# Attention scores as stacked full-array fp32r products

**Trace summary.** One profiled execution on the slowest core, in us unless ns is written; L12 is line 12 of the kernel. 1 busy time (PEld: TensorE's weight loads), 2 busy tenths in 40 slices (PEclk: granted clock), 3 DMA queues, 4 the chain that ended last, 5 costly groups with the idle time before them and its releaser, 6 DMA issues.

```text
span 2835.6 us, 50763 instructions
## 1 busy us (share of the span) xinstructions
PE 2776.1 (98%) x17620; PEld 2679.4 (94%) x17620; DVE 1236.4 (44%) x2799; ACT 927.3 (33%) x2337; POOL 1428.7 (50%) x2133
## 2 busy tenths in 40 slices
PE   7999999999999999999999999999999999999997
PEld 7999999999998999989899989998999899899996
DVE  5455354445337002663645174516541654500244
ACT  5435424433533113541422042304220432311343
POOL 3354345435437555566455645564556454455552
PEclk9999999999999999999999999999999999999997
DMA  5322122122124336872112111211121113333686
GB/s 179 108 77 70 59 78 78 42 76 78 59 81 159 99 98 192 265 234 61 50 46 68 51 38 53 65 55 40 51 61 59 38 46 109 125 98 99 197 257 211
DMA packets 370347, 277.17 MB, mean 98 GB/s; under 512 B 14441, under 2 KB 345514, under 8 KB 369066
## 3 DMA queue, kind: packets, MB, share of 16 engines
q1 hardware_dynamic: 310236, 185.37, 21.9%
q10 hardware_dynamic: 59942, 89.65, 9.3%
HBM read 217.19 MB, written 62.10 MB: 98 GB/s over the span
## 4 chain that ended last, share of the span: by engine, by line
PE 90%; DVE 4%; DMA 2%; ACT 1%; issue 1%; POOL 1%; ACTq 0%; POOLq 0%; DVEq 0%; SPq 0%
PE ps L565 55%; PE ps L666 21%; PE ps L604 3%; PE ps L736 3%; PE ps L762 2%; PE ps L749 2%; PE ps L652 2%; DVE xsp L1443 1%; PE ps L538 1%; DMA raw<-in_a_w_out 1%; DMA out_y_prompt<-stg 1%; DMA xp<-in_state_h 0%; ACT pt L1197 0%; DVE q L1677 0%; PE ps L851 0%
## 5 line engine op out<-in xcount | busy, mean ns | idle before, releaser
L565 PE MATMUL ps<-xsp,wsp 128*128 128x344 f32 (+2 forms) x10080 | 1642.3, 321 | 0.0
L565 PEld LDWEIGHTS ps<-xsp,wsp 128*128 128x128 f32 x10080 | 1586.0, 188 | 39.9 <-issue 37.8
L666 PE MATMUL ps<-xsp,wsp 128*128 128x320 f32 (+1 forms) x4032 | 647.7, 322 | 3.4 <-POOL wsp L484 3.3
L666 PEld LDWEIGHTS ps<-xsp,wsp 128*128 128x128 f32 x4032 | 640.8, 188 | 5.6 <-POOL wsp L484 3.4
L426 POOL CAST wsp<-raw 128x512 fp32r<-128x512 f32 x268 | 219.3, 818 | 627.3 <-PE ps L565 330.9
L431 POOL TENSOR_SCALAR raw<-raw,prm 128x128 f32<-128x128 f32 x640 | 235.0, 385 | 473.1 <-PE ps L565 447.6
L428 POOL TENSOR_TENSOR wsp<-raw,wsp 128x512 fp32r<-128x512 f32 x268 | 404.9, 1511 | 48.6 <-POOL wsp L426 48.6
L1542 DVE TENSOR_TENSOR acc<-acc,stg 128x640 f32<-128x640 f32 (+1 forms) x64 | 73.3, 1145 | 516.5 <-ACT stg L1079 257.8
L484 POOL TENSOR_TENSOR wsp<-raw,wsp 128x512 fp32r<-128x512 f32 x128 | 171.2, 1348 | 131.5 <-ACT wsp L1048 130.8
L930 ACT ACTIVATE raw<-raw,prm 128x128 f32<-128x128 f32 x496 | 153.4, 389 | 242.5 <-DMA raw<-in_a_w_in 141.2
L438 POOL TENSOR_TENSOR wsp<-raw,wsp 128x512 fp32r<-128x512 f32 x160 | 209.9, 1312 | 29.3 <-POOL wsp L435 29.3
(11 more groups left out here) (210 smaller groups left out, 2427.8 us busy)
## 6 DMA issues: line engine op xcount, KB each, us to landing
raw<-in_a_w_in SPq DMA_DIRECT2D x128, 256.0 KB, 2.8
raw<-in_a_w_out SPq DMA_DIRECT2D x128, 256.0 KB, 2.8
raw<-in_b_w_qg SPq DMA_DIRECT2D x128, 256.0 KB, 2.8
raw<-in_b_w_out SPq DMA_DIRECT2D x128, 256.0 KB, 2.7
o_t<-stg ACTq DMA_DIRECT2D x32, 320.0 KB, 2.3
xsp<-o_t ACTq DMA_DIRECT2D x16, 640.0 KB, 5.1
xsp<-x_t ACTq DMA_DIRECT2D x16, 640.0 KB, 7.0
x_t<-rc ACTq DMA_DIRECT2D x8, 1032.0 KB, 4.3
```

The source lines that it names most:

```text
L565: return pe.matmul(ps[:, b0 + g, 0:w], wsp[:, slots[j], wh, k, :], xsp[:, kk, xh, at:at + w], start=(j == 0 and k == 0 and n == 0), stop=( ...
L666: op = pe.matmul(ps[:, b0 + g, 0:w], wsp[:, j, wh, k, :], xsp[:, j * QK + k, xh, at:at + w], start=(j == 0 and k == 0 and n == 0), stop=(j ...
```

**Timings so far.**

| what | before |
|---|---|
| time, median of 3 runs | 2839.41 us (2838.73 to 2840.5) |
| the profiled execution | 2837.41 us, span 2835.6 us |
| TensorE busy | 2776.1 us, 98% |
| VectorE, ScalarE, GpSimd busy | 44%, 33%, 50% |
| score products (L736) in the chain that ended last | 3% |
| granted TensorE clock, mean | 0.988 of full speed |

**Computes.**

```python
def sink_attend(q, k, v, dist, valid, sinks, table):
    s = jnp.einsum('...qhgd,...khd->...hgqk', q, k).astype(jnp.float32) * (1.0 / math.sqrt(HEAD_DIM))
    s = s + rel_bias(dist, table)
    s = jnp.where(valid, s, NEG_INF)
    sk = sinks.astype(jnp.float32).reshape(N_KV_HEADS, GROUP, 1, 1)
    m = jnp.maximum(jnp.max(s, axis=-1, keepdims=True), sk)
    p = jnp.exp(s - m)
    p = p / (jnp.sum(p, axis=-1, keepdims=True) + jnp.exp(sk - m))
    o = jnp.einsum('...hgqk,...khd->...qhgd', p, v.astype(jnp.float32))
    return o.astype(q.dtype)
...
def swa_layer(x, k, v, k_past, v_past, g_pre, g_post, w_qg, sinks, w_out, table):
    B, T, _ = x.shape
    xn = rmsnorm(x, g_pre)
    q, gate = jnp.split(xn @ w_qg, 2, axis=-1)
    q = q.reshape(B, T, N_KV_HEADS, GROUP, HEAD_DIM)
...
        o = banded_attention(q, k, v, sinks, table)
...
    y = o.reshape(B, T, ATT_WIDTH) * jax.nn.silu(gate)
    return x + rmsnorm(y @ w_out, g_post)
```

**Change tried.** Queries and keys are split into high and low parts. `keh` and `kel` hold the high and the low keys of one head, twice, on rows 0 to 63 and 64 to 127. `qa` holds high and low query parts of the pair's first head stacked on 128 rows, `qb` low and high ones of the second. A block's scores are four products over 128 rows: each of `qa` and `qb` with `keh` and then `kel`. ScalarE copies the high parts of two blocks at a time, VectorE subtracts for the low ones. The first column group of an evicted query chunk is signalled by itself. `keh` and `kel` take the memory of `raw`; in the attention layer the weights land in the low half of their slot instead.

```diff
+    wland = sb("wland", [P, NQ, 2, QK, P], where=z)[:, :, 1]
+    keh = sb("keh", [P, SEQ], F32R, where=z)
+    kel = sb("kel", [P, SEQ], F32R, where=z)
-    k2 = sb("k2", [P, NT], where=z)
+    qa = sb("qa", [P, 4 * BLK], F32R, where=z)
+    qb = sb("qb", [P, 4 * BLK], F32R, where=z)
...
-                chunk(w, off, b + c * NQ)
+                for n in range(NQ):
+                    sp.wait_ge(S["w_used"], i * 40 + (c * NQ + n - NQ + Q_B + 1 + CREDIT))
+                    sp.dma_start(wland[:, n, :, :], w[:, n * QK:(n + 1) * QK, bass.ds(off, P)]).then_inc(RAW[n], 16)
...
+        sp.wait_ge(S["smp_pe"], 4 * (B_ITERS - 1) + 2)
         first_chunks(w_ob, W_O2, slice(0, NQ))
...
             pe.wait_ge(S["s_read"], n + 1)
-            if b == 0:
-                pe.wait_ge(S["psum_read"], i * NBC + Q_CHUNK[j] + C_B + 3)
-            e, lo = j // 2, max(b - 1, 0) * BLK
-            for hf in range(2):
-                keys, r = (k1 if hf == e else k2), slice(hf * HD, hf * HD + HD)
-                op = pe.matmul(ps[:, bank + hf, (BLK if b == 0 else 0):2 * BLK], q[r, j % 2, b * BLK:(b + 1) * BLK],
-                               keys[r, lo:(b + 1) * BLK], start=True, stop=True)
+            if b % 2 == 0:
+                pe.wait_ge(S["q_lo"], i * 16 + (j * 4 + b // 2 + 1))
+            if b == 0 and j in (0, 2):
+                pe.wait_ge(S["ke_lo"], i * 2 + (j // 2 + 1))
+            lo, ring = max(b - 1, 0) * BLK, slice(b % 4 * BLK, b % 4 * BLK + BLK)
+            for hf, queries in enumerate((qa, qb)):
+                for n, ke in enumerate((keh, kel)):
+                    op = pe.matmul(ps[:, bank + hf, (BLK if b == 0 else 0):2 * BLK], queries[:, ring], ke[:, lo:(b + 1) * BLK],
+                                   start=(n == 0), stop=(n == 1))
...
+        def query_high(i, j, p):
+
+            cols, ring = slice(p * 256, p * 256 + 256), slice(p % 2 * 256, p % 2 * 256 + 256)
+            scored = i * 32 + j * NBLK + 2 * p - 2
+            if p == 0:
+                act.wait_ge(S["q_head"], i * 4 + (j + 1))
+            if p == 1:
+                act.wait_ge(S["psum_read"], i * NBC + Q_CHUNK[j] + C_B + 3)
+            if scored > 0:
+                act.wait_ge(S["s_done"], scored)
+            act.activation(qa[0:HD, ring], q[0:HD, j % 2, cols], ACT.Copy)
+            act.activation(qb[HD:P, ring], q[HD:P, j % 2, cols], ACT.Copy).then_inc(S["q_hi"], 1)
...
+                    todo.append((ATT_AT[j] * 8 + max(p * 2 - 2, 0), 1.5 + 0.1 * p if p else 0.05, lambda j=j, p=p: query_high(i, j, p)))
...
+        def query_low(i, j, p):
+
+            cols, ring = slice(p * 256, p * 256 + 256), slice(p % 2 * 256, p % 2 * 256 + 256)
+            dve.wait_ge(S["q_hi"], i * 16 + (j * 4 + p + 1))
+            dve.tensor_tensor(qa[HD:P, ring], q[0:HD, j % 2, cols], qa[0:HD, ring].bitcast(F32), ALU.subtract)
+            dve.tensor_tensor(qb[0:HD, ring], q[HD:P, j % 2, cols], qb[HD:P, ring].bitcast(F32), ALU.subtract).then_inc(S["q_lo"], 1)
...
-                evac(cc, q[:, j % 2, :], c % 2, scale=0.125, last=S["psum_read"], cols=B_COLS)
+                evac(cc, q[:, j % 2, :], c % 2, scale=0.125, head=S["q_head"], last=S["psum_read"], cols=B_COLS)
                 dve.wait_ge(S["psum_read"], cc + 3)
+                query_low(i, j, 0)
...
+            todo += [(ATT_AT[j] * 8 + max(p * 2 - 2, 0), 4, lambda j=j, p=p: query_low(i, j, p)) for j in range(4) for p in (1, 2, 3)]
```

More of the change, by code:

```diff
@@ L97, in program @@
     land = xsp[:, :, :, :].bitcast(F32)
+    z = ExitStack()
+    wland = sb("wland", [P, NQ, 2, QK, P], where=z)[:, :, 1]
+    z.close()
     wsp = sb("wsp", [P, NQ, 2, QK, P], F32R)
+    z = ExitStack()
+    keh = sb("keh", [P, SEQ], F32R, where=z)
+    kel = sb("kel", [P, SEQ], F32R, where=z)
+    z.close()
     raw = sb("raw", [P, NQ, QK, P])
@@ L161, in program @@
     kcv = k1[:, 0:SEQ].rearrange("p (b n) -> p b n", n=P)
-    kst = k2[:, 0:SEQ].rearrange("p (b n) -> p b n", n=P)
+    kst = raw[:, 0:2].rearrange("p a b c -> p (a b) c")
     sp_, spT = kvo[0:HD, 0, :], kvo[:, 1, 0:HD]
@@ L181, in program @@
         "b_in1 v_turned v_hi v_lo kv_ready pt_lo o_low kv_out yb_out0 yb_out1 fin_ready fin_turned fin_sb fin_out0 "
-        "fin_out1 ys_out smp_k_in smp_v_in smp_b_in smp_q smp_pe smp_act smp_dve ones_ready b_used w_hi2 x1_hi x1_lo x1_acc").split()}
+        "fin_out1 ys_out smp_k_in smp_v_in smp_b_in smp_q smp_pe smp_act smp_dve ones_ready b_used w_hi2 x1_hi x1_lo x1_acc ke_hi ke_lo q_head q_hi q_lo").split()}
     LAND = [S[f"land_in{i}"] for i in range(NQ)]
@@ L352, in group @@
         def group(i, first):
-            b = i * 40 + W_B
             for c, (what, j) in enumerate(B_CHUNKS):
@@ L494, in group @@
                 for j in range(NQ):
-                    split(j, i * NBC + c + 1 + loads[j], i * 40 + c * NQ + j - NQ + Q_B, i * 40 + c * NQ + j + 1 + W_O1B,
-                          R_GKV if c < 2 else R_BPRE, j * QK, gained=i * 40 + c * NQ + j + 1)
-        with pool.Fori(0, B_ITERS) as i:
+                    n = i * 40 + (c * NQ + j + 1)
+                    hold(pool, RAW[j], (i * NBC + (c + 1 + loads[j])) * 16)
+                    hi, lo, w = wsp[:, j, 0], wsp[:, j, 1], wland[:, j]
+                    for k in range(QK):
+                        row = R_GKV if c < 2 else R_BPRE
+                        op = pool.tensor_scalar(w[:, k], w[:, k], prm[:, j * QK + k, row:row + 1], 1.0, ALU.mult, ALU.mult)
+                    op.then_inc(S["w_gained"], 1)
+                    hold(pool, S["w_gained"], n)
+                    for k in range(QK):
+                        op = pool.tensor_scalar(hi[:, k], w[:, k], 1.0, 1.0, ALU.mult, ALU.mult)
+                    op.then_inc(S["w_hi"], 1)
+                    hold(pool, S["w_hi"], n + W_O1B)
+                    pool.tensor_tensor(lo, w, hi.bitcast(F32), ALU.subtract).then_inc(S["w_split"], 1)
+        for j in range(NQ):
+            split(j, loads[j] + 1, j - NQ + Q_B, j + 1 + W_O1B, R_GKV, j * QK, gained=j + 1)
+        group(0, range(1, NBC))
+        with pool.Fori(1, B_ITERS) as i:
             group(i, range(NBC))
@@ L1161, in keys_values @@
         def keys_values(i):
-            act.wait_ge(S["psum_read"], i * NBC + C_B + 3)
-            act.activation(k2[0:HD, :], k1[HD:P, :], ACT.Copy)
-            act.activation(k2[HD:P, :], k1[0:HD, :], ACT.Copy)
             act.wait_ge(S["v_turned"], i + 1)
@@ L1178, in keys_values, with key_high @@
             act.dma_start(sv[:, col], ol[HD:HD + NB, 0:P]).then_inc(S["kv_out"], 16)
+        def key_high(i, e):
+            if e == 0:
+                act.wait_ge(S["psum_read"], i * NBC + C_B + 3)
+                act.wait_ge(S["w_split"], W_B + NQ + CREDIT)
+            else:
+                hold(act, S["s_done"], i * 32 + 16)
+            for half in range(2):
+                op = act.activation(keh[half * HD:half * HD + HD, :], k1[e * HD:e * HD + HD, 0:SEQ], ACT.Copy)
+            op.then_inc(S["ke_hi"], 1)
+        def query_high(i, j, p):
[9 more added lines that the diff above has]
+            act.activation(qb[HD:P, ring], q[HD:P, j % 2, cols], ACT.Copy).then_inc(S["q_hi"], 1)
         def exps(i, j, b):
@@ L1245, in attention @@
         def attention(i, last):
-            todo = [(16, 0, lambda: keys_values(i))]
+            todo = [(9, 0, lambda: key_high(i, 0)), (16, 0, lambda: keys_values(i)), (41, 0, lambda: key_high(i, 1))]
+            for j in range(4):
+                for p in range(4):
+                    todo.append((ATT_AT[j] * 8 + max(p * 2 - 2, 0), 1.5 + 0.1 * p if p else 0.05, lambda j=j, p=p: query_high(i, j, p)))
             todo += [(72, 0, lambda: sample_keys(i)), (73, 1, lambda: sample_new_key(i)), (75, 1, lambda: sample_turned(i)),
@@ L1409, in _, with evac @@
         own.link(dve.memset(u[:, 0:4], 0.0))
-        def evac(c, dst, which, scale=None, last=None, cols=A_COLS):
+        def evac(c, dst, which, scale=None, head=None, last=None, cols=A_COLS):
             chunk_done(dve, c)
@@ L1420, in evac @@
                                                   op0=ALU.mult, op1=ALU.mult)
+                if head is not None and g == 0:
+                    op.then_inc(head, 1)
                 if last is None:
@@ L1693, in values_lo, with key_low @@
             op.then_inc(S["v_lo"], 1)
+        def key_low(i, e):
+            dve.wait_ge(S["ke_hi"], i * 2 + (e + 1))
+            rows_e = slice(e * HD, e * HD + HD)
+            for half in range(2):
+                op = dve.tensor_tensor(kel[half * HD:half * HD + HD, :], k1[rows_e, 0:SEQ], keh[rows_e, :].bitcast(F32), ALU.subtract)
+            op.then_inc(S["ke_lo"], 1)
+        def query_low(i, j, p):
[3 more added lines that the diff above has]
+            dve.tensor_tensor(qb[0:HD, ring], q[HD:P, j % 2, cols], qb[HD:P, ring].bitcast(F32), ALU.subtract).then_inc(S["q_lo"], 1)
         def chunk_out(i, c):
@@ L1756, in attention @@
             todo.append((2 * 8 + 3, 0, lambda: values_lo(i)))
```

(2 more changed lines are left out.)

**Effect.** New time over old: 1.0143, so slower.

| what | before | after |
|---|---|---|
| time, median | 2839.47 us (4 runs) | 2879.85 us (4 runs, 2876.91 to 2884.02) |
| ratio to before | 1 | 1.0143, 95% interval 1.0125 to 1.0161 |
| span of the profiled execution | 2835.6 us | 2876.9 us |
| TensorE busy in it | 2776.1 us | 2754.3 us |
| VectorE busy in it | 1236.4 us | 1362.0 us |

The change made the kernel slower by 1.4%, 40 us. TensorE is busy for 21.8 us less and the span is 41.3 us longer, so TensorE stands still for 63 us more.

What follows compares the result with a forecast made beforehand. TensorE was taken to bound the stage, so score time is paid in full: 2839.4 - 18 (scores) + 4 (2 for pair starts, 2 for the stage's ends), about 2825 us; predicted 2826 us, range 2814 to 2839.

Steps and rivals of the forecast that it cites:

- the step that failed: On VectorE, subtractions of 0.7 us per two blocks were said to fit into its 1.26 us wait for the exponentials.
- the tight place: Start of the second pair: eviction plus subtraction about 2.1 us against 2.9 us of products; 2 us allowed in all.
- undisturbed durations: VectorE's subtractions were put at a quarter of a 1.25 us 1024-column one, 0.7 us for each two blocks.
- The saving: TensorE's scores: 0.64 to about 0.48 us, 0.16 us less in each of 112 blocks, about 18 us.
- The landing: Weight loads into their own slot's half follow the last use; GpSimd already waits for it; 2 us allowed.
- the two ends of the layer: At the attention stage's two ends, where slots come free faster, 2 us was allowed for the later weight loads.
- The sum: Whole kernel: 2839.4 - 18 + 4, about 2825 us.
- The other side that the prediction named: TensorE waits 0.35 us per block for query pieces or probabilities: 45 us, 2866 us; chance of over 0.2% slower 0.10.

**Why the prediction was wrong.**

The main cause: the subtractions that the change puts on VectorE lengthen a loop through VectorE that TensorE waits for. With them the kernel takes 2879.9 us, without any of them 2827.8 us, so they cost 52 us, against 11.5 us that the rest of the change gains.

**The loop, and the step that failed.** TensorE turns the probabilities of a block; ScalarE copies them, VectorE takes their low part, then the maxima of a newer block, and then adds up the output of an older one. The next product with the values waits for that addition. The prediction said that the subtractions fit into the 1.26 us in which VectorE waits for the exponentials. It had read that wait at the third block of a pair, where no output addition is due yet; there the subtractions did fit, with 0.37 us of idle time left. In the blocks in the middle of a pair 0.57 us of addition stands in that time and 0.76 or 0.77 us of it is left, while the two subtractions take 0.88 us (the prediction had 0.7), and they were put ahead of the addition, which comes later by all of that. TensorE's waits ahead of the product with the values rose from 5.8 to 64.2 us. The kernel before with only the subtractions of the query pieces added, read by nobody, took 2865.6 us, 27 us more: VectorE's added work, with the holds by GpSimd that are told below, is enough for half of the loss. With the subtractions of the second to fourth pieces moved one place later, behind the addition, the changed kernel took 2856.3 us; with those left out, 2852.9 us. So 24 to 27 us hang on those pieces, and most of it on their place. ScalarE's added copies did not hold up this loop: in all 47 cases in which the exponentials' first operation came next behind copies, ScalarE stood idle for at least 0.7 us between them.

**The start of a pair and the keys.** The prediction named the start of a second pair as the tight place, summed 2.1 us from the eviction's start to the first subtracted piece, and allowed 2 us for all such starts. It took 3.97 us where one pair follows straight on another: the three evictions 1.36 us, then 0.78 us for ScalarE's copies, which the sum had left out, then subtractions of 0.42 and 1.39 us, the second one held by GpSimd. All of it stands ahead of the output addition, and TensorE waited 3.1 to 3.2 us there, once in each iteration, where before it waited 0.2 us at most. In the first iteration the granted clock behind that idle time, from 1367.5 to 1370.5 us, was 0.51 of full speed, that is the 1.2 GHz level, where before it was 1.00; in the other three iterations it was 0.52 to 0.61 over such a stretch. The subtraction of the second head's keys, 2.54 us for its two halves, for which the prediction had no term, left another wait of 1.90 us in each iteration. When the first pieces and the keys were left out too, the time went from 2852.9 to 2827.8 us, another 25 us.

**GpSimd.** The prediction counted VectorE's operations at undisturbed durations. An operation of VectorE with two SBUF inputs, or a scaling from SBUF to SBUF, that comes while GpSimd subtracts two operands (1.31 us) waits until it ends: 1.19 us for one of 128x2 elements that takes 0.16 us elsewhere. A reciprocal with one input ran in its usual 0.17 us inside such a time. This was there before, in stretches in which VectorE was ahead of its need, but the change made it more: set against the same operations elsewhere, VectorE's operations that began inside such a subtraction took 16 us more in all before, 35 us more in the kernel without VectorE's new work and 55 us more after (estimates from the three traces). With GpSimd's subtraction replaced by four one-operand operations of about the same total time, and all of the change's VectorE work kept, the kernel took 2850.7 us, 29 us less. Operations of one operand hold VectorE too: inside one of 0.40 us the 128x2 operation took 0.30 us in the median of 43 cases. So the length of a single GpSimd operation is the likelier reason than its second operand; no run parted the two. That loss and the 52 us are not separate sums: VectorE's work takes the slack, and GpSimd's hold then shows.

The Trainium skill, "SBUF — State Buffer", section "SBUF: two separate sides", says that VectorE and GpSimd share one pair of SBUF ports as an exclusive lock, held for a whole instruction, and that a VectorE operation with two SBUF inputs needs it against a GpSimd one that reads SBUF. The trace agrees: the 128x2 operation ended 0.03 us after GpSimd's 1.28 us one.

**The saving was mis-sized, the other way.** The prediction took 0.16 us for each block of scores, 18 us. The scores gave 0.18 us (0.64 to 0.46 us), and the 18 projection products behind them gave another 0.10 us (2.93 to 2.83 us), which no step had counted. In all TensorE was busy for 36.7 us less in the kernel without the VectorE work. The weight loads show the second part: before, they stood idle for 37.8 us ahead of projection products for no releaser that the profile shows, 0.3 us at a time, and after the change for 0.7 us. That the float32 product in front keeps the next weights from loading early is my reading; no run tried it.

**The landing was right in the main.** The kernel before with only the new landing of the weights took 2838.4 us against 2838.6 us. The 2 us allowed for the two ends of the layer were 5.5 us at the last one: TensorE's wait there is 10.0 to 11.6 us in all kernels that hold the output weights back for the single tokens' scores, and 5.0 to 6.1 us in the three that do not. No run took that wait away by itself.

**The sum.** From 2839 us, 36.7 us of TensorE's time off and 6 us at the layer's end on is 2809 us. Without VectorE's new work 21 us of waits more than before stay (26.7 against 5.8 us), which makes 2830 us, and 2828 us were measured. About 6 of these 21 us lie at the starts of second pairs, where VectorE still waits 0.7 to 0.8 us for ScalarE's copies and TensorE then 1.4 to 2.3 us, once in each iteration. From there the first pieces and the keys bring 25 us, the later pieces 27 us, and that is 2880 us. The other side that the prediction named, 0.35 us of waits in each block, was the one that came, with 58.4 / 128 = 0.46 us in the mean; TensorE waited for the output addition, though, not for query pieces or probabilities.

**What to carry to other kernels.**

Before adding work to an engine that is idle half of the time, follow the loop that the busy engine waits for around one whole period, in the middle of the steady state, and sum its durations in the added operation's place; an idle gap of the first blocks says little. A faster product shortens the time that this loop has, so its gain and the added work must be weighed together. And where two engines hold each other back, a loop without slack pays for it at once; shorter single operations on the engine that holds may then be worth more than fewer of them.

**What was not expected of the hardware.**

- A VectorE operation of 0.16 us took 1.19 us while GpSimd ran a two-operand subtraction of 128x512 (1.28 us); four one-operand operations of about the same total time in its place made the kernel 29 us faster. One-operand operations of 0.40 us held the same VectorE operation to 0.30 us in the median.
- The 18 projection products behind the float32 scores took 2.93 us, behind those of the split high and low parts (fp32r) 2.83 us; why is not shown.
- After 3.2 us without products the granted clock was 0.51 of full speed over the next 3 us, and the four products of 128 columns then took 0.41 us each in the records in place of 0.27 us.
